# The norms in front of the linear attention run chunk by chunk, on other engines, with one activation table for logarithm and exponential

### What is the reference?

```python
def rmsnorm(x, w):
    xf = x.astype(jnp.float32)
    y = xf * lax.rsqrt(jnp.mean(xf * xf, axis=-1, keepdims=True) + NORM_EPS)
    return (y * w.astype(jnp.float32)).astype(x.dtype)
...
    for i in range(DEPTH_2):
        y = rmsnorm(h, pre_norm[i])
        j = i // N_MIXERS
        if i % N_MIXERS == 0:
            y = attention_mixer(y, attn_w_in[j], attn_q_norm[j], attn_k_norm[j], attn_w_out[j],
                                ang_row, ang_col)
        else:
            y = gla_mixer(y, gla_w_in[j], gla_gk_up[j], gla_gk_bias[j], gla_o_norm[j], gla_w_out[j])
        h = h + rmsnorm(y, post_norm[i])
```

### What does the change do?

- `act_norm` and its like find both Ln and Exp in one table, loaded by hand behind the second gate of each attention head and once in front of the output units.
- The last square of `y` goes straight into TensorE's sum instead of through GpSimd.
- VectorE scales two chunks, adds them to `X` itself, and makes the low parts one pair behind; GpSimd no longer adds. The split of the second half of the weights moves from ahead of this chain into it.
- TensorE goes through the 16 chunks once, and for each feeds the 32-wide unit and the first unit of head 0, then sums the chunk's squares in PSUM.
- The loads put the blocks of these two units in that order. For head 0 the gate logits come behind unit 5 instead of ahead of it.
- GpSimd clears its buffers ahead of the output units of the attention. For that, the gate weights of the second direction lie in a constant's place that is free by then.

```diff
@@ -330,6 +330,10 @@
         def dve_norm(dve, k, N):
             dve.wait_ge(s_rs, 2 * k + 2)
 
+        def ln_exp_table(act):
+
+            act.preload_act_table_set("natural_log_exp_and_others")
+
         def act_norm(act, k, N):
             act.wait_ge(s_nrm, k + 1)
             invert_rms(act, [(RS[:, 0:N], psN[:, 0:N])], s_rs, k)
...
@@ -902,6 +906,8 @@
             act.wait_ge(evacuated, ga_unit(j, m) + 1)
             g = G[:, TM * (2 * j - 2 + m):TM * (2 * j - 1 + m)]
             act.activation(g, g, ACT.Silu).then_inc(ga_sg, 1)
+            if m:
+                ln_exp_table(act)
 
         GC = T // GLA_C
         lqk, lvr = wide(0, 4), wide(1088, 2)
...
@@ -918,8 +924,7 @@
         lvm = lvm_all[0:META]
         lr_all = W[:, 6436:6708]
         lr = lr_all[0:32]
-        lgk_all = W[:, 7120:7632].rearrange("p (s d) -> p s d", s=2)
-        lgk = lgk_all[0:32]
+        lgk_all = (W[:, 7120:7376], con[:, K_DIST:K_DIST + T])
         lrs = W[:, 7632:7888]
         lk = G[:, 4352:8448].rearrange("p (s n c t) -> p s n c t", s=2, n=GC, c=2)
         lkm = G[:, 8448:8576].rearrange("p (n c t) -> p n c t", n=GC, c=2)
...
@@ -1210,14 +1216,16 @@
             with sp.Fori(1, 4) as i:
                 for s in range(4):
                     load_unit(sp, U_AO + s, 4, i, w_ao, P * s + 4 * P * i)
-            load_unit(sp, U_LR, 0, 0, w_gi, 6144, w=32)
+            for h in range(2):
+                load_block(sp, U_LR + h, 0, 0, 0, w_gi[:, h * HB:(h + 1) * HB, 6144:6176], w=32)
+                load_block(sp, U_LR + h, 1, 0, 0, w_gi[:, h * HB:(h + 1) * HB, 1024:1024 + P])
 
             def gla(h, gates=True, heads=True):
                 if gates:
                     for m in range(4):
                         load_unit(sp, U_GL + m, 12, h, w_gi, 4096 - 512 + P * m + 512 * h)
                 if heads:
-                    for m in range(4):
+                    for m in range(0 if gates else 1, 4):
                         load_unit(sp, U_GL + 4 + m, 12, h, w_gi,
                                   1024 * (1 - m // 2) + P * (m % 2) + 256 * h)
                     for m in range(4):
...
@@ -1272,13 +1280,29 @@
             with pe.Fori(1, 4) as i:
                 for s in range(4):
                     mm_unit(pe, U_AO + s, 4, i, AH, AL, TM)
-            pe_norm(pe, 3, TM)
-
-            dst = psU[U_LR % 2][0:32, 0:TM]
-            for h in range(2):
-                pe.wait_ge(c_lo, 56 + 8 * h)
-                mm_block(pe, U_LR, h, 0, 0, BH, BL, 8 * h, dst, TM, w=32, start=h == 0, stop=h == 1)
-            pe_norm(pe, 4, TM)
+            pe.wait_ge(c_acc, 63)
+            pe.matmul(psN[:, 0:TM], i2048, ACC, start=True, stop=False).then_inc(c_acc, 1)
+            pe.wait_ge(c_sq, 64)
+            pe.matmul(psN[:, 0:TM], i2048, SQ[:, 1, :], start=False, stop=True).then_inc(s_nrm, 1)
+
+            low = ((psU[U_LR % 2][0:32, 0:TM], 32), (psU[(U_LR + 1) % 2][:, 0:TM], P))
+            pe.wait_ge(evacuated, U_LR)
+            for kc in range(KC):
+                h, k = divmod(kc, HB)
+                pe.wait_ge(c_lo, 48 + kc + 1)
+                for s, (dst, w) in enumerate(low):
+                    b = 2 * (U_LR + h) + s
+                    if k == 0:
+                        pe.wait_ge(lo_ready, b + 1)
+                    wh, wl = hi[:, b % 4, k * w:(k + 1) * w], lo[:, b % 4, k * w:(k + 1) * w]
+                    pe.matmul(dst, wh, BH[:, kc, :], start=kc == 0, stop=False)
+                    pe.matmul(dst, wh, BL[:, kc, :], start=False, stop=False)
+                    mm = pe.matmul(dst, wl, BH[:, kc, :], start=False, stop=kc == KC - 1)
+                    if k == HB - 1:
+                        mm.then_inc(block_done, 1)
+                pe.wait_ge(xs_sq, kc + 1)
+                mm = pe.matmul(psN[:, 0:TM], i2048, SQ[:, kc % 2, :], start=kc == 0, stop=kc == KC - 1)
+                mm.then_inc(xs_acc if kc < KC - 1 else s_nrm, 1)
 
             def gla(h, gates=True, heads=True):
                 unit = lambda m, N: mm_unit(pe, U_GL + m, 12, h, BH, BL, N)
...
@@ -1292,9 +1316,12 @@
                     gl_ssqs(pe, h - 1)
                     unit(3, T)
                 if heads:
-                    unit(4, TM)
-                    gl_logits(pe, h, not gates)
+                    if gates:
+                        unit(4, TM)
+                        gl_logits(pe, h)
                     unit(5, TM)
+                    if not gates:
+                        gl_logits(pe, h, True)
                     unit(6, T)
                     unit(7, T)
                     unit(8, TM)
...
@@ -1318,7 +1345,8 @@
             with pe.Fori(1, 4) as i:
                 for s in range(4):
                     mm_unit(pe, U_GO + s, 4, i, AH, AL)
-            pe_norm(pe, 5, T)
+            pe.wait_ge(c_acc, 80)
+            pe.matmul(psN[:, 0:T], i2048, ACC[:, 0:T], start=True, stop=True).then_inc(s_nrm, 1)
 
 
         def act_second(act):
...
@@ -1361,15 +1390,15 @@
                 for s in range(4):
                     split_hi(act, U_AO + s + 1, 4, i)
                     y_square(act, U_AO, 48, i, s, TM)
-            split_hi(act, U_LR + 1, 0, 0)
             act_norm(act, 3, TM)
-            with act.Fori(0, KC // 2) as i:
-                for s in range(2):
-                    kc = 2 * i + s
-                    act.wait_ge(yr, kc + 1)
-                    act_chunk(act, 48 + kc, kc, V_PRE + KC, BH, TM)
-                    act_square(act, 64 + kc, s, kc, TM)
-
+            for kc in range(KC):
+                act.wait_ge(yr, kc + 1)
+                act_chunk(act, 48 + kc, kc, V_PRE + KC, BH, TM)
+                if kc >= 2:
+                    act.wait_ge(xs_acc, kc - 1)
+                act.activation(SQ[:, kc % 2, :], X[:, kc, :], ACT.Square).then_inc(xs_sq, 1)
+                if kc == 3:
+                    split_hi(act, U_LR + 1, 0, 0)
             act_norm(act, 4, TM)
             act.wait_ge(gl_zero, 1)
 
...
@@ -1486,15 +1515,23 @@
                 for s in range(4):
                     split_lo(dve, U_AO + s + 1, 4, i)
                     y_evac(dve, U_AO, i, s, TM)
-            split_lo(dve, U_LR + 1, 0, 0)
             dve_norm(dve, 3, TM)
-            with dve.Fori(0, KC) as kc:
-                y_scale(dve, kc, V_POST, TM)
-            with dve.Fori(0, KC) as kc:
+            for m in range(KC // 2):
+                k = slice(2 * m, 2 * m + 2)
+                for kc in (2 * m, 2 * m + 1):
+                    y_scale(dve, kc, V_POST, TM)
+                dve.wait_ge(ys, 2 * m + 2)
+                dve.tensor_tensor(X[:, k, :], X[:, k, :], y[:, k, :], ALU.add).then_inc(yr, 2)
+                if m == 3:
+                    split_lo(dve, U_LR + 1, 0, 0)
+                if m:
+                    for kc in (2 * m - 2, 2 * m - 1):
+                        dve_chunk(dve, 48 + kc, kc, V_PRE + KC, BH, BL, TM)
+            for kc in (KC - 2, KC - 1):
                 dve_chunk(dve, 48 + kc, kc, V_PRE + KC, BH, BL, TM)
 
             dve_norm(dve, 4, TM)
-            done(dve, U_LR, 0, 0)
+            dve.wait_ge(block_done, 2 * U_LR + 3)
             evac(dve, U_LR, 0, 0, lr, TM, hi_p=32)
             dve.wait_ge(gl_zero, 1)
             cl = Chain(dve, ch_second)
...
@@ -1580,19 +1617,20 @@
 
             with pool.Fori(0, GQ_KV - 1) as j:
                 ga_split(pool, j)
-            squares(48, TM)
-            with pool.Fori(0, KC) as kc:
-                y_add(pool, kc, 0, TM, yr)
-            squares(64, TM)
-
-
-            pool.wait_ge(s_nrm, 5)
+            pool.wait_ge(aq_lo, GQ_KV)
             for dst in (lk[:, 0, 0, :, GLA_C:P], lk[:, 0, 2, :, 3 * GLA_C:T], lk[:, 1, 1, :, 0:GLA_C],
                         lk[:, 1, 3, :, P:3 * GLA_C], lcum[:, :, :, 0:1]):
                 pool.memset(dst, 0.0)
             pool.memset(lvm_all, 0.0)
-            pool.memset(lgk_all, 0.0).then_inc(gl_zero, 1)
-            squares(80, T)
+            pool.memset(lgk_all[1], 0.0)
+            for s in range(3):
+                pool_square(pool, 48 + s, s % 2, TM, s == 0)
+            with pool.Fori(0, 3) as i:
+                for s in range(4):
+                    pool_square(pool, 51 + 4 * i + s, (s + 1) % 2, TM)
+            pool.wait_ge(s_nrm, 4)
+            pool.memset(lgk_all[0], 0.0).then_inc(gl_zero, 1)
+            squares(64, T)
             with pool.Fori(0, KC) as kc:
                 y_add(pool, kc, KC, T, x_final)
 
```

### What did one profiled run look like?

One profiled execution on the slowest core, in us unless ns is written; L12 is line 12 of the kernel. 1 busy time (PEld: TensorE's weight loads), 2 busy tenths in 40 slices (PEclk: granted clock), 3 DMA queues, 4 the chain that ended last, 5 costly groups with the idle time before them and its releaser, 6 DMA issues.

```text
span 2645.3 us, 52118 instructions
## 1 busy us (share of the span) xinstructions
PE 2529.9 (96%) x19980; PEld 2465.9 (93%) x19980; DVE 1465.7 (55%) x2203; ACT 1198.3 (45%) x1679; POOL 160.8 (6%) x208
## 2 busy tenths in 40 slices
PE   6999999989999999999999998999999959999997
PEld 4999999989999999999999998999998949999996
DVE  4666425764565555455545556555554466755645
ACT  4555313443454444334333445555554345655542
POOL 2000210000001000000000001000000140000002
PEclk9999979999999999999999999999999979999998
DMA  6556754446666666666666656544443535545552
GB/s 180 163 162 162 191 144 120 112 111 185 173 182 176 174 186 180 189 176 187 181 183 179 185 151 188 162 133 136 136 142 97 164 84 157 156 131 143 143 152 71
DMA packets 806842, 411.79 MB, mean 156 GB/s; under 512 B 48132, under 2 KB 802624, under 8 KB 806464
## 3 DMA queue, kind: packets, MB, share of 16 engines
q1 hardware_dynamic: 803216, 397.47, 54.2%
q0 software_dynamic: 2944, 10.49, 1.3%
q10 hardware_dynamic: 576, 2.36, 0.2%
HBM read 408.17 MB, written 2.10 MB: 155 GB/s over the span
## 4 chain that ended last, share of the span: by engine, by line
PE 86%; DVE 5%; issue 4%; ACT 3%; POOL 1%; DMA 0%; DVEq 0%; ACTq 0%; SPq 0%; POOLq 0%
PE ps_unit L245 25%; PE ps_unit L247 25%; PE ps_unit L246 25%; DVE w_lo L232 1%; ACT w_hi L225 1%; PE ps_score L529 1%; PE ps_score L945 1%; POOL work L301 1%; PE ps_out L790 0%; PE ps_norm L790 0%; DVE work L2282 0%; DVE work L327 0%; PE ps_score L574 0%; PE ps_score L575 0%; PE ps_score L769 0%
## 5 line engine op out<-in xcount | busy, mean ns | idle before, releaser
L232 DVE TENSOR_TENSOR w_lo<-raw,w_hi 128x1024 fp32r<-128x1024 f32 (+1 forms) x764 | 899.2, 1218 | 250.1 <-ACT w_hi L225 249.7
L225 ACT ACTIVATE w_hi<-raw 128x1024 fp32r<-128x1024 f32 (+1 forms) x764 | 776.5, 1047 | 451.5 <-PE ps_unit L247 450.6
L245 PE MATMUL ps_unit<-b_hi,w_hi 128*128 128x256 f32 (+1 forms) x3216 | 922.0, 287 | 35.3 <-DVE b_lo L291 33.2
L247 PE MATMUL ps_unit<-b_hi,w_lo 128*128 128x256 f32 (+1 forms) x3216 | 916.6, 285 | 0.0
L246 PE MATMUL ps_unit<-b_lo,w_hi 128*128 128x256 f32 (+1 forms) x3216 | 915.0, 285 | 0.0
L245 PE MATMUL ps_unit<-a_hi,w_hi 128*128 128x256 f32 (+2 forms) x2832 | 820.5, 290 | 24.1 <-DVE w_lo L232 8.3
L246 PE MATMUL ps_unit<-a_lo,w_hi 128*128 128x256 f32 (+2 forms) x2832 | 810.6, 286 | 0.0
L247 PE MATMUL ps_unit<-a_hi,w_lo 128*128 128x256 f32 (+2 forms) x2832 | 810.0, 286 | 0.0
L245 PEld LDWEIGHTS ps_unit<-b_hi,w_hi 128*128 128x128 f32 x3216 | 607.2, 189 | 42.7 <-DVE b_lo L291 34.4
L247 PEld LDWEIGHTS ps_unit<-b_hi,w_lo 128*128 128x128 f32 x3216 | 607.7, 189 | 0.7
L246 PEld LDWEIGHTS ps_unit<-b_lo,w_hi 128*128 128x128 f32 x3216 | 605.0, 188 | 1.4
(11 more groups left out here) (362 smaller groups left out, 1654.6 us busy)
## 6 DMA issues: line engine op xcount, KB each, us to landing
raw<-in_w_in SPq DMA_DIRECT2D x152, 512.0 KB, 4.7
raw<-in_attn_w_in SPq DMA_DIRECT2D x96, 512.0 KB, 4.5
raw<-in_gla_w_in SPq DMA_DIRECT2D x96, 512.0 KB, 4.6
raw<-in_w_ffn_gate SPq DMA_DIRECT2D x88, 512.0 KB, 4.6
raw<-in_w_ffn_up SPq DMA_DIRECT2D x88, 512.0 KB, 4.5
raw<-in_w_ffn_down SPq DMA_DIRECT2D x64, 512.0 KB, 4.6
raw<-in_w_out SPq DMA_DIRECT2D x32, 512.0 KB, 4.6
raw<-in_attn_w_out SPq DMA_DIRECT2D x32, 512.0 KB, 4.7
```

The source lines that it names most:

```text
L225: act.activation(hi[:, b % 4, 0:size], raw[:, b % 8, 0:size], ACT.Copy)\
L232: dve.tensor_tensor(lo[:, b % 4, 0:size], raw[:, b % 8, 0:size], hi[:, b % 4, 0:size], ALU.subtract).then_inc(lo_ready, 1)
L245: pe.matmul(dst, wh, xh[:, k0 + k, 0:N], start=start and k == 0, stop=False)
L247: mm = pe.matmul(dst, wl, xh[:, k0 + k, 0:N], start=False, stop=stop and k == kb - 1)
```

### How long did it take before?

| | |
|---|---|
| time, median of 3 runs (lowest to highest) | 2646.23 us (2642.56 to 2650.50) |
| profiled execution: its own time / span of the profile | 2647.13 us / 2645.3 us |
| TensorE matmul busy | 2529.9 us, 96% |
| VectorE / ScalarE / GpSimd busy | 1465.7 us, 55% / 1198.3 us, 45% / 160.8 us, 6% |
| chain that ended last, share of TensorE | 86% |
| VectorE weight split, 128x1024, x764 | 1218 ns each |
| ScalarE weight split, 128x1024, x764 | 1047 ns each |
| mean granted TensorE clock | 0.974 |

### What did the forecast say?

A serial chain over the residual, TensorE idle, was taken to bound the stretch; 17.7 us gain, less 2 for the clock and 2 to 3 for head 0, plus perhaps 1 for table loads, gave 2632.5 us, range 2626 to 2640.

### Faster or slower?

New time over old: 0.9967, so close to no change.

The changed kernel takes 2638.47 us (median of 8 runs, 2636.62 to 2640.33); the kernel before, timed with it, 2644.19 us (8 runs, 2642.56 to 2650.50). The ratio is 0.9967 with a 95% interval of 0.9957 to 0.9977, so 2644.19 x 0.0033 = 8.7 us faster, clear of the noise. The two medians alone lie 5.72 us apart, so the whole time gives the size of the gain only to a few us. The profiled execution took 2636.62 us, its span is 2634.8 us.

A forecast was written before the change was run, and what follows sets the result against it.

The forecast's parts named there:

- That the serial chain bounds the stretch and TensorE idles in it: In the changed stretch a serial chain over the residual binds; TensorE's matmuls wait 25.87 us for the first low chunk.
- The start of the scaling: Ahead of the loop: with the weight split and both table loads gone, scaling begins near 2134.2 instead of 2137.3 us.
- The pace of the loop: VectorE alone takes about 2.3 us per step, 18 to 20 us in all; last chunk near 2155.5, unit 5 about 2160.
- The clock: TensorE's clock after two pauses: 2 us taken off the gain.
- The wait in front of unit 5: Behind the loop, unit 5 waits near 4 us for Ln, Exp and a weight split on two engines.
- Head 0's late gate work: Head 0's gate work starts a unit later while ScalarE and VectorE keep splitting: 2 to 3 us off the gain.
- Fewer loads in the attention: Fewer table loads in the attention heads give perhaps 1 us, since TensorE hardly waits there.
- the 17.7: Gain in us up to unit 5: it begins about 2160 instead of 2179.5, with the logits, 1.8 us, now after it.
- The strongest case for a slower kernel: Half clock through the loop and two 6 us units, head 0's late gates costing another: 2655 us; slower, chance 0.04.

### Why the forecast held its range and yet promised too much

**The cause of the gain.** The kernel gained 9.73 us in one stretch, from VectorE's copy of the last chunk of `y` to its evacuation of head 1's first gate (97.51 to 87.78 us); the other 0.8 us between the profiled spans are spread over the rest. Undone one at a time, three parts of the change each cost about 3 of it. With the squares of the new residual summed by GpSimd again, the stretch was 3.25 us longer; with TensorE going through the two units behind the loop over the chunks instead of chunk by chunk in it, 3.03; with Ln and Exp loading a table each, 2.76. These sum to 9.04. With the additions back on GpSimd it was 0.21 us shorter, so that part gave nothing. So no single part is the cause: the serial chain got shorter, by the table and by keeping GpSimd's sums off it, and TensorE's matmuls were partly hidden in what was left. Each of these numbers is from one trace. The new place of the weight split, the last square of `y` that goes straight into TensorE's sum, and the order of the loads and of the logits were not undone alone, and parts undone alone need not add up exactly.

**That the serial chain bounds the stretch and TensorE idles in it: right.** TensorE waited 25.87 us before and 4.93 us after. The wait before was for the first eight low parts, which the 32-wide unit took at once, and not for the first, as the forecast read it; the changed kernel starts on the first.

**The start of the scaling: right, a little low.** Forecast was 3.1 us sooner; it began 2.92 us behind the last copy of `y` instead of 6.90, so 4.0 us sooner. The trace shows Ln and Exp with no load between, where each load took 1.28 us. By the Trainium skill, "ScalarE: Activation LUTs", section "Table sets: the hidden batching unit", one set holds exp and ln both; the trace agrees, with no load at either place. The forecast did not name the last square of `y`: as it no longer goes through GpSimd, the sum that Ln waits for ends 1.9 us behind the copy instead of 2.8, which is the size of the 0.9 us that came on top.

**The pace of the loop: the step that failed.** The forecast had the last chunk ready near 2155.5 us, with TensorE nearly done by then, so that unit 5, the next tile of head 0, would begin at 2160. The last low part ended at 2158.96, the last sum at 2161.2, and unit 5 began at 2165.09. VectorE's work on a pair of chunks was sized nearly right, 2.48 us for 2.3 forecast. What was missed is what TensorE's own work costs in the loop. With only the sums of squares left in it and the two units behind it, Ln began 26.95 us behind the last copy of `y` instead of 31.18, so feeding the units chunk by chunk held the chain up by 4.23 us. TensorE spends 1.21 us on a chunk, because a sum of squares in plain 32-bit costs 0.46 us where a matmul of the kernel's rounded type costs 0.126; the first chunks took 2.26 us, at half clock. With squares and matrix in that rounded type a chunk took 0.88 us and the stretch was 3.14 us shorter. By the Trainium skill, "FP8 and Floating Point Precision", section "TensorE Precision Notes", true 32-bit takes four passes; the trace agrees roughly, 0.46 / 0.126 being 3.7, though it shows only two records. ScalarE's two buffers of squares pass the pace on: its squares waited 9.2 us for sums, and the next high part stands behind each of them. That a third buffer would free it was not tried. In the middle of the loop it is not TensorE that holds: there the chain of waits runs through the weight split and VectorE's pairs.

**The clock: right in kind, half in size.** Two us were taken off for it. Kept at full clock by matmuls that nothing reads, the stretch was 4.05 us shorter: 1.84 in the loop, whose first chunks take 2.26 us at half clock, and 2.20 in unit 5, which took 6.31 instead of 8.51 us to its logits. The 1.84 us lie in the same loop as the 4.23 above and are not counted again.

**The wait in front of unit 5: right.** Near 4 us forecast, 3.91 measured.

**Head 0's late gate work, 2 to 3 us: it did not come.** From the start of unit 5 to head 1's first gate the changed kernel takes 52.73 us, 1.82 of it the logits; the kernel before, from the end of its logits, 48.40. Of the 2.5 us between them the half clock in unit 5 explains 2.2. TensorE has no wait there: VectorE and ScalarE caught up.

**Fewer loads in the attention, 1 us: nothing.** ScalarE is busy 72.80 us instead of 81.81 between 1700 and 1850 us, but TensorE was fully busy there already.

Together: the terms of the forecast add up to 17.7 - 2 - 2.5 + 1 = 14.2 us. To unit 5, 49.11 - 35.05 - 1.82 = 12.24 us came of the 17.7, with the loop's half clock already in it. Behind it 2.20 us went to the clock and 0.3 to the rest, which leaves 9.73. So 5.46 us were missed up to unit 5, 1 in the attention and 0.2 more on the clock, against 2.2 of the 2.5 us for head 0 that were never lost. Forecast 2632.5 us, measured 2638.47, within 2626 to 2640 but near its upper end, and partly by luck, as these misses have opposite signs.

The strongest case for a slower kernel, half clock through the loop and two units and a late head 0, came true in part of its first half only: the clock was back within the third chunk, and fell again for most of unit 5.

### What carries over to other kernels?

When work moves onto an engine that idled, count what it takes there at the rate of its number type and at the clock that the idling leaves; here TensorE went from waiting to holding up the chain by 4.23 us, and that is most of the missing gain; hiding 12 us of matmuls in the chain paid 3. A chain with several engines is shortened by what stands on it and by what slows it from beside it: additions moved off GpSimd gave nothing, sums moved off it 3.25 us. Undo each part alone and read the stretch, since a whole time that varies by several us hides parts of 3.

### What had not been expected of the hardware

- A matmul of 272 columns in plain 32-bit took 0.46 us at full clock, the rounded 32-bit type 0.126. At half clock the latter stand 0.227 us apart. By the Trainium skill, "TensorE: Matmul & The Clock Gate", section "Wait — 56ns, not 53.3ns?", matmuls of N columns start N / 1.2 GHz apart at the lower clock; the trace agrees, 272 / 1.2 GHz being 0.227 us.
- After 4.93 us of idling TensorE came back at half clock, and again after 3.91 us; 34 and 26 idle matmuls kept it at 1.00 and gave 4.05 us.
- VectorE's operations with two inputs in SBUF slow where GpSimd works beside them: next to its additions, which take 0.91 us each, two low parts took 1.93 us instead of 0.91; next to its sums of squares two scalings took 1.44. By the Trainium skill, "SBUF — State Buffer", section "Who interferes with whom", a VectorE instruction with two inputs in SBUF contends with a GpSimd instruction that reads SBUF, over a port pair that one holds at a time; the trace agrees in kind, as the 1.93 us of the two low parts lie beside two of GpSimd's additions, 1.83 us together.
- The time at which the last copy of `y` starts moved between 2125.45 and 2134.68 us over eight profiles. Between the earliest and the latest of them TensorE's waits ahead of it differ by 0.9 us in all, but the granted clock was 0.86 and 0.95 in the two stretches from 300 to 400 and from 400 to 500 us in the former, 0.81 and 0.90 in the latter. Why it differs stays open.
